# Gate products over 128 partitions and four constant products ahead of the first projection, in an eight-core decoder trunk step

## The chip, the cores and the metric

The kernel runs on all eight cores of one Trainium2 chip. Each core computes its own 64 prompt positions and one or two of the sample tokens, and no core waits for another. The metric is the device time of the slowest core in microseconds (us), and the number given for a kernel is the median of its runs. TensorE (PE in the profile) runs its clock at one of two levels, 1.2 or 2.4 GHz, and the profile lists for every stretch which share of 2.4 GHz was granted.

## What is computed

The reference is one inference step of a two-layer trunk. Layer 0 has gated linear attention (GLA) and retention behind one input projection; layer 1 has a short gated convolution; each is followed by a convolutional feed-forward network (ConvFFN) and every sublayer by a layer norm. The change touches the gate of the GLA part:

```
z = x @ w_in
q_g, k_g, v_g, a_lr, r_g, q_r, k_r, v_r, g_r = jnp.split(z, ...)
log_a = jax.nn.log_sigmoid(a_lr @ w_gate_up + b_gate) / GLA_TAU
o_g, s_gla = chunked_gated_linear_attention(q_g, k_g, v_g, log_a, s_gla)
```

Here x has 1024 features, a_lr has rank 16 and w_gate_up is 16 by 256.

## The kernel before

All weights come from HBM as 99 units of 1 MB (w_units). To keep float32 accuracy on TensorE's faster fp32r passes, every weight unit and every activation is split in two: ScalarE (ACT) copies the leading part (w_hi, line 994), VectorE (DVE) subtracts it for the rest (w_lo, line 1208), and a product is then three passes, hi by hi, lo by hi and hi by lo (lines 620 to 622, function `products`). Some products stay in plain float32, which takes two passes of the array each: the starters, the gate products, the chunk sums (lines 689 and 690) and some ConvFFN outputs (line 842).

The order of the work on every engine up to the first feed-forward network is one list, STEPS, which all engines walk. Each entry of the kind "pre" or "win" is a piece: a tile of up to 128 tokens by 256 columns of the input projection, with eight feature blocks k. `piece` (line 632) writes it.

At the start TensorE runs 28 constant products, ones by ones, into bank 7 of PSUM (lines 866 and 867, STARTERS). Piece 0 then goes in two halves of four blocks. For the first half it waits for the split of x (x_split, DVE line 1217), runs eight narrow products of the low-rank path (`low_pair`, lines 627 and 628), waits at line 647 for the rest of the first half of weight unit 0 (first_lo_made, DVE line 1223), and runs twelve projection passes. The second half does the same with its own waits. The loads behind all this go through SyncE's queue (SP): x in four parts, unit 0 in two, in the order in which they are split.

The low-rank sums of both halves of the tokens land in rows 0 to 31 of PSUM bank 6. ACT copies them to a_lr (line 1018), whose row 32 holds ones, since GpSimd (POOL) set the whole tile to 1.0 at its start (line 560). `up` holds w_gate_up twice and the bias as row 32 (33 rows, loaded by POOL's queue at line 561). So one product over 33 partitions adds hi part, lo part and bias. `gates` (line 670) makes it for the 72 window tokens, `gate_pre` (line 677) for one chunk of 128 prefix tokens. Both are called from inside piece 3: `gates` behind its block 0, and the four `gate_pre` behind blocks 1 to 4, so that gate products in plain float32 alternate with projection passes.

Behind piece 3 TensorE works through further pieces, the chunk sums of `suffix` (line 683, from 128 partitions), the score tree, the states, and the retention output (`ret_out`, line 795); then come the output projection, two ConvFFN and the short convolution.

Of the kernel before, what the change touches and what calls it, by code (L numbers as in the profile page):

```python
# [27 lines left out]
P = 128  # L28
# [4 lines left out]
T = 512  # L33
# [16 lines left out]
GH, GDK, DV, RH, RDK = 4, 64, 128, 4, 128  # L50
GG = GH * GDK // P
RANK = 16
# [223 lines left out]
def build(nc, x_slots, x_rows, w_low, w_units, gate_up, vecs_in, tabs_in, masks_in, gla_in, ret_in, ln_rows, ret_rows, gla_row,  # L276
# [4 lines left out]
    def sem(name):  # L281
        if name not in made:
            made[name] = ctx.enter_context(nc.semaphore(name))
        return made[name]
# [5 lines left out]
    def sb(name, shape, dt=F32, offset=None):  # L290

        n = int(np.prod(shape[1:])) * (1 if dt == U8 else 4)
        o = at[0] if offset is None else offset
        if offset is None:
            at[0] += n + -n % 64
        assert at[0] <= base + room, (name, at[0] - base - room)
        return nc.alloc_sbuf_tensor_at(name, shape, dt, offset=o)

    def bc(a, dim, n):
        a = a.unsqueeze(dim)  # L300
        return a.broadcast_to([*a.shape[:dim], n, *a.shape[dim + 1:]])

    with ctx:
# [14 lines left out]
        start = at[0]  # L318
# [11 lines left out]
        start = at[0]  # L330
# [14 lines left out]
        mask_words = sb("mask_words", [P, LEVELS + 1, NT], F32, at[0])  # L345
        hm_hi, hm_lo = sb("hm_hi", [P, KD, NT], F32R), sb("hm_lo", [P, KD, NT], F32R)
        masks = sb("masks", [P, LEVELS + 1, NT], U8)
        up = sb("up", [2 * RANK + 1, GH * GDK])
        ones = sb("ones", [P, P])
        a_lr = sb("a_lr", [2 * RANK + 1, T])  # L350
        v_tok = sb("v_tok", [P, 3, 256])
        la_win, cum = sb("la_win", [P, GG, TP]), sb("cum", [P, GG, TP])
        gate_w = sb("gate_w", [P, GG, NT])
# [36 lines left out]
        ps = ctx.enter_context(nc.psum_tensor("ps", [P, 8, 512], F32))  # L390
# [5 lines left out]
        def vec(name, i=0, n=1):  # L396
            o, _ = VEC[name]
            return vecs[:, o + i:o + i + n]
# [24 lines left out]
        STARTERS = 28  # L423
# [21 lines left out]
        def wait_piece(e, *key):  # L445

            n = next(m for p, m in piece_no.items() if p[:-1] == key)
            e.wait_ge(piece_free[n % PROJ], n // PROJ + 1)
# [53 lines left out]
        def wait_split(e, n):  # L502

            if n in PLAIN:
                e.wait_ge(loaded[RAW_SLOT[n]], 16 * turn_of(RAW_SLOT, n))
            else:
                e.wait_ge(lo_made, splits_up_to(n))

        def parts(n, k):

            return (a.rearrange("p (k c) -> p k c", k=k) for a in (lead_of(n), low(n)))
# [46 lines left out]
        @block.gpsimd  # L558
        def _(e):
            e.memset(a_lr[:, :], 1.0).then_inc(sem("a_cleared"), 1)  # L560
            e.dma_start(up[:, :], gate_up).then_inc(sem("up_loaded"), 16)
            e.memset(la_win[:, :, :], 0.0)
            e.memset(k_g[:, :, :], 0.0)
            e.memset(q_g[:, :, :], 0.0)
            e.memset(dk[:, :, :], 0.0)
            e.memset(sc_g[:, :, :], 0.0)
            e.memset(q_gd[:, :, :, :], 0.0)
            e.memset(q_rd[:, :, :, :], 0.0)
            e.memset(k_t[:, :, :, :], 0.0)
            e.memset(q_t[:, :, :, :], 0.0).then_inc(sem("cleared"), 1)  # L570

            e.wait_ge(sem("vecs_loaded"), 16)
            o, n = VEC["ffn_past0"][0], DEPTH * 2 * NU * NSAMP
            m = 2 * KD * NSAMP
            e.dma_start(past_out[:, 0:n], vecs[:, o:o + n]).then_inc(sem("stored"), 16)
            e.dma_start(past_out[:, n:n + m], vec("sc_past", 0, m)).then_inc(sem("stored"), 16)

            e.wait_ge(sem("state_added"), 2 * NC)
            for j in range(2):
                e.dma_start(ret_g[:, j, :], ret_rows[j].partition_broadcast(NT)).then_inc(sem("ret_rows_loaded"), 16)  # L580

            e.wait_ge(sem("gla_row_loaded"), 16)
            for j in range(2):
                wait_piece(e, "win", "r_g", j)
            e.tensor_tensor(z_r["r_g"][:, :, :], z_r["r_g"][:, :, :], bc(gla_g[:, :], 1, GH), ALU.mult).then_inc(sem("gla_gained"), 1)
            e.wait_ge(sem("ret_rows_loaded"), 32)
            for j in range(2):
                wait_piece(e, "win", "g_r", j)
            for j in range(2):
                e.tensor_tensor(ret_g[:, j, :], ret_g[:, j, :], z_r["g_r"][:, :, :].rearrange("p h v -> p (h v)"), ALU.mult).then_inc(sem("ret_gained"), 1)  # L590
            e.wait_ge(sem("f_g_made"), 1)
            e.dma_start(gla_new, f_g[:, :, :, :]).then_inc(sem("stored"), 16)
            def load_rows(n):
                if n:
                    e.wait_ge(sem("x_tok_made"), 2 * n)
                e.dma_start(rows[:, 0, :], ln_rows[n, 0].partition_broadcast(NT)).then_inc(sem("rows_loaded"), 16)
                e.dma_start(rows[:, 1, :], ln_rows[n, 1].partition_broadcast(NT)).then_inc(sem("rows_loaded"), 16)


            e.wait_ge(piece_done, len(pieces))  # L600
            load_rows(0)

            e.wait_ge(sem("f_r_made"), NV)
            e.dma_start(ret_new, f_r[:, :, :, :]).then_inc(sem("stored"), 16)
            load_rows(1)
            e.wait_ge(sem("last_made0"), NQ)
            e.dma_start(last0, last[0][:, :, :]).then_inc(sem("stored"), 16)
            load_rows(2)
            e.wait_ge(sem("lastc_made"), N_GROUPS)
            e.dma_start(last_c, lastc[:, :, :]).then_inc(sem("stored"), 16)  # L610
            load_rows(3)
            e.wait_ge(sem("last_made1"), NQ)
            e.dma_start(last1, last[1][:, :, :]).then_inc(sem("stored"), 16)
            e.wait_ge(sem("stored"), 7 * 16)

        @block.tensor
        def _(e):
            def products(out, hi, lo, wh, wl, start, stop):

                e.matmul(out, hi, wh, start=start, stop=False)  # L620
                e.matmul(out, lo, wh, start=False, stop=False)  # L621
                return e.matmul(out, hi, wl, start=False, stop=stop)  # L622

            def low_pair(half, k):

                c = slice(half * XHALF, (half + 1) * XHALF)
                e.matmul(ps[0:2 * RANK, 6, c], low_parts[:, k, :], xp_hi[:, half, k, :], start=k == 0, stop=False, skip_group_check=True)
                mm = e.matmul(ps[0:RANK, 6, c], low_parts[:, k, 0:RANK], xp_lo[:, half, k, :], start=False, stop=k == KD - 1, skip_group_check=True)
                if half and k == KD - 1:
                    mm.then_inc(sem("low_summed"), 1)  # L630

            def piece(n, un, c0, n_rows):
                if n:
                    wait_split(e, un)
                if n >= PROJ:
                    e.wait_ge(piece_free[n % PROJ], n // PROJ)
                wh, wl = parts(un, KD)
                for k in range(KD):
                    if n in (0, 2) and k % XK == 0:
                        e.wait_ge(sem("x_split"), n + k // XK + 1)  # L640
                    if n == 0 and k % XK == 0:
                        if k == 0:
                            e.wait_ge(sem("low_split"), 1)
                        for kk in range(k, k + XK):
                            low_pair(0, kk)
                        if k == 0:
                            e.wait_ge(sem("first_lo_made"), 1)
                        else:
                            wait_split(e, un)
                    if n == 2 and k == XK:  # L650
                        for kk in range(XK, KD):
                            low_pair(1, kk)
                    if n == 2 and k < XK:
                        low_pair(1, k)
                    c = slice(c0 % XHALF, c0 % XHALF + n_rows)
                    mm = products(ps[0:n_rows, n % PROJ, 0:UC], xp_hi[:, c0 // XHALF, k, c], xp_lo[:, c0 // XHALF, k, c], wh[:, k, :], wl[:, k, :],
                                  k == 0, k == KD - 1)
                    if n == 3 and k == 0:
                        gates()
                    if n == 3 and 0 < k <= NC:  # L660
                        gate_pre(k - 1)
                mm.then_inc(piece_done, 1)

            def win(name, j, un):
                piece(piece_no[("win", name, j, un)], un, WIN0, NT)
# [197 lines left out]
                    "turn_ret": turn_ret, "ret_scores": ret_scores, "turn_keys_g": turn_keys_g, "state": state, "gla_out": gla_out, "gla_inc": gla_inc,  # L863
                    "ret_begin": ret_begin, "ret_out": ret_out, "ret_inc": ret_inc, "turn_mix": turn_mix, "mix_out": mix_out}
            e.wait_ge(sem("ones_made"), 1)
            for i in range(STARTERS):
                e.matmul(ps[:, 7, 0:P], ones[:, :], ones[:, :], start=True, stop=True)
            for s in STEPS:
                if s[0] in todo:
                    todo[s[0]](*s[1:])  # L870
# [854 lines left out]
```

## Time and profile before

| what | us |
|---|---|
| median of three runs (437.01 to 448.32) | 438.4 |
| the profiled execution, its own time | 440.14 |
| its span, first to last instruction of the slowest core (core 0) | 438.2 |
| span of the quickest core (core 6) | 432.2 |
| TensorE busy in the span of core 0 | 416.3 |
| VectorE busy | 350.1 |
| ScalarE busy | 264.7 |

The profiled execution has 1.9 us outside its span. The times of instructions and the stretches named below count from the start of a core's span. A TensorE row names the contraction rows and the columns held in the array as 33*128, and what streams through as 33x256; a plain float32 product stands as two such rows (x2). A row's time in brackets is the idle time of its engine just before it, with what ended it.

### The profile page before, as it was taken

To read this page: it belongs to the slowest core of one execution; us is meant where nothing else is said; L and a number is where in the kernel's file an instruction comes from. 1 tells how busy PE (TensorE), PEld (TensorE's weight loads), DVE (VectorE), ACT (ScalarE), POOL (GpSimd) and SP (SyncE) were. 2 spreads that over 40 slices of the span, in tenths; PEclk is the share of its full clock that TensorE was granted. 3 is DMA by queue.
4 is the path that set the end of the run, shared out by engine and by line. 5 is a ranking of instruction groups with operands and counts; after the bars stand their busy time and mean duration, and the time that the engine had idled before them with its cause. 6 is when DMAs were issued, how large, how long until landed. Compare 5 with 4: busy or idle time off the path is not lost.

```text
span 438.2 us, 6434 instructions; the slowest of 8 cores (432.2 to 438.2 us)
## 1 busy us (share of the span) xinstructions
PE 416.3 (95%) x2458; PEld 301.9 (69%) x2458; DVE 350.1 (80%) x642; ACT 264.7 (60%) x334; POOL 17.7 (4%) x35
## 2 busy tenths in 40 slices
PE   8899999999999999989999999999989999999993
PEld 8779999999999865656556554666755656556550
DVE  1545966687653689999998797989999999999965
ACT  2538532432435564798577767487745997687740
POOL 4000100000120000100000000000000000000000
PEclk9888999999999999999999999999999999999997
DMA  7996931330608999999999999999999999999600
GB/s 168 350 335 180 334 103 49 98 123 8 187 1 245 299 335 340 360 273 335 340 342 340 338 348 335 315 337 342 331 344 304 353 337 336 352 340 337 230 11 25
DMA packets 17712, 114.60 MB, mean 262 GB/s; under 512 B 2189, under 2 KB 2453, under 8 KB 5010
## 3 DMA queue, kind: packets, MB, share of 16 engines
q1 hardware_dynamic: 16306, 109.94, 76.2%
q0 software_dynamic: 1376, 4.26, 2.9%
q8 instruction: 19, 0.31, 0.3%
q14 instruction: 11, 0.09, 0.1%
HBM read 112.35 MB, written 1.84 MB: 261 GB/s over the span
## 4 chain that ended last, share of the span: by engine, by line
PE 53%; DVE 31%; DMA 11%; ACT 3%; issue 2%; SPq 0%; ACTq 0%; DVEq 0%
PE ps L620 14%; PE ps L622 13%; PE ps L621 13%; DVE w_lo L1208 12%; DMA w_raw<-w_units 7%; DVE late_lo L1208 6%; DMA late_raw<-w_units 4%; PE ps L842 4%; DVE x_tok L1486 1%; ACT w_hi L994 1%; DVE u L1522 1%; DVE xn L1482 1%; DVE u L1518 1%; PE ps L757 1%; PE ps L679 1%
## 5 line engine op out<-in xcount | busy, mean ns | idle before, releaser
L1208 DVE TENSOR_TENSOR w_lo<-w_raw,w_hi 128x2048 fp32r<-128x2048 f32 x57 | 129.0, 2285 | 25.7 <-ACT w_hi L994 25.7
L994 ACT ACTIVATE w_hi<-w_raw 128x2048 fp32r<-128x2048 f32 x57 | 108.4, 1914 | 22.2 <-DMA w_raw<-w_units 22.0
L620 PE MATMUL ps<-w_hi,xp_hi 128*128 128x256 f32 (+1 forms) x280 | 82.9, 296 | 1.7 <-DVE w_lo L1223 1.7
L621 PE MATMUL ps<-w_hi,xp_lo 128*128 128x256 f32 (+1 forms) x280 | 80.3, 287 | 0.0
L622 PE MATMUL ps<-w_lo,xp_hi 128*128 128x256 f32 (+1 forms) x280 | 80.3, 287 | 0.0
L620 PE MATMUL ps<-w_hi,x_hi 128*72 128x512 f32 (+1 forms) x140 | 54.7, 391 | 1.8 <-ACT u_tok L1139 1.1
L620 PEld LDWEIGHTS ps<-w_hi,xp_hi 128*128 128x128 f32 (+1 forms) x280 | 52.0, 186 | 5.3 <-issue 2.5
L622 PE MATMUL ps<-w_lo,x_hi 128*72 128x512 f32 (+1 forms) x148 | 55.6, 376 | 0.0
L621 PE MATMUL ps<-w_hi,x_lo 128*72 128x512 f32 (+1 forms) x140 | 53.2, 380 | 0.0
L621 PEld LDWEIGHTS ps<-w_hi,xp_lo 128*128 128x128 f32 (+1 forms) x280 | 52.2, 186 | 0.0
L622 PEld LDWEIGHTS ps<-w_lo,xp_hi 128*128 128x128 f32 (+1 forms) x280 | 52.1, 186 | 0.0
L1208 DVE TENSOR_TENSOR late_lo<-late_raw,w_hi 128x2048 fp32r<-128x2048 f32 x14 | 31.8, 2284 | 2.0 <-ACT w_hi L994 2.0
L994 ACT ACTIVATE w_hi<-late_raw 128x2048 fp32r<-128x2048 f32 x14 | 26.7, 1917 | 7.3 <-DMA late_raw<-w_units 7.3
L620 PEld LDWEIGHTS ps<-w_hi,x_hi 128*72 128x72 f32 x140 | 19.8, 141 | 14.4 <-issue 2.4
L1139 ACT ACTIVATE u_tok<-ps,tabs 72x512 f32<-72x512 f32 (+1 forms) x30 | 19.2, 648 | 15.6 <-PE ps L622 11.0
L620 PE MATMUL ps<-w_hi,h_hi 128*72 128x512 f32 x60 | 24.2, 403 | 4.6 <-DVE h_lo L1539 3.4
L620 PE MATMUL ps<-late_hi,x_hi 128*72 128x512 f32 (+1 forms) x76 | 28.5, 376 | 0.0
L622 PEld LDWEIGHTS ps<-w_lo,x_hi 128*72 128x72 f32 x148 | 20.9, 141 | 11.0
L1162 ACT ACTIVATE u<-ps,vecs 128x72 f32<-128x72 f32 x88 | 28.5, 403 | 0.0
L621 PE MATMUL ps<-late_hi,x_lo 128*72 128x512 f32 (+1 forms) x76 | 28.0, 369 | 0.0
L621 PEld LDWEIGHTS ps<-w_hi,x_lo 128*72 128x72 f32 x140 | 19.8, 141 | 11.2 <-issue 0.9
L622 PE MATMUL ps<-late_lo,x_hi 128*72 128x512 f32 (+1 forms) x68 | 25.9, 381 | 0.0
(254 smaller groups left out, 677.6 us busy)
## 6 DMA issues: line engine op xcount, KB each, us to landing
w_raw<-w_units SPq DMA_DIRECT2D x72, 1024.0 KB, 16.0
late_raw<-w_units SPq DMA_DIRECT2D x27, 1024.0 KB, 17.5
rows<-ln_rows POOLq DMA_DIRECT2D x8, 288.0 KB, 11.9
xp_raw<-x_slots SPq DMA_DIRECT2D x4, 512.0 KB, 10.7
w_raw<-w_units SPq DMA_DIRECT2D x2, 512.0 KB, 10.3
tabs<-tabs_in SPq DMA_DIRECT2D x1, 817.0 KB, 17.2
ret_new<-f_r POOLq DMA_DIRECT2D x1, 768.0 KB, 10.4
ss_r<-ret_in SPq DMA_DIRECT2D x1, 512.0 KB, 10.1
```

Of the source, the lines that this page charges most:

```text
L620: e.matmul(out, hi, wh, start=start, stop=False)
L621: e.matmul(out, lo, wh, start=False, stop=False)
L622: return e.matmul(out, hi, wl, start=False, stop=stop)
L679: mm = e.matmul(ps[:, 3 + c // 2, (c % 2) * 256:(c % 2) * 256 + 256], a_lr[:, c * P:(c + 1) * P], up[:, :], start=True, stop=True)
L757: mm = e.matmul(ps[:, 4, i * DV:(i + 1) * DV], kr_tok[:, c, i * RDK:(i + 1) * RDK], v, start=(c == 0 and i == 0), stop=(c == LAST), skip_g ...
L842: mm = e.matmul(ps[0:NT, ACCUM[i], :], h[:, kk + f, :], w[:, f, i * HALF:(i + 1) * HALF], start=kk + f == 0, stop=kk + f == NF - 1)
L994: e.activation(lead_of(n), raw(n), ACT.Copy).then_inc(hi_made, 1)
L1139: e.activation(u_tok[:, r % 4, 0:tiles * P], ps[0:NT, ROWS[r % 2], 0:tiles * P], ACT.Copy, scale=tab("is_token", NT)).then_inc(rows_copied, 1)
L1162: e.activation(u[:, i % 3, f, :], b[:, f, :], ACT.Identity, bias=vec("ffn_w%d" % l, 3 * NU + 4 * i + f), scale=vec("ffn_w%d" % l, 2 * NU + ...
L1208: e.tensor_tensor(low(n), raw(n), lead_of(n).bitcast(F32), ALU.subtract).then_inc(lo_made, 1)
L1482: link(e.scalar_tensor_tensor(xn[:, s], xn[:, s], ln_mean[:, 0:1], rows[:, 0, s], ALU.subtract, ALU.mult))
L1486: e.scalar_tensor_tensor(x_tok[:, s], xn[:, s], rstd[:, 0:1], rows[:, 1, s], ALU.mult, ALU.add).then_inc(sem("x_tok_made"), 1)
```

## The change

`a_lr` and `up` become tiles of 128 partitions in place of 33. POOL sets all of `up` to zero ahead of loading its 33 rows, waits for that, and then issues the load; a_lr's added rows keep the 1.0 of the memset. The gate products read all 128 rows, and the added ones contribute 1.0 times 0. Second, the loop of the starters becomes a function, and four more of these products stand in piece 0, between the first eight low-rank products and the wait for first_lo_made.

```
-        up = sb("up", [2 * RANK + 1, GH * GDK])
+        up = sb("up", [P, GH * GDK])
         ones = sb("ones", [P, P])
-        a_lr = sb("a_lr", [2 * RANK + 1, T])
+        a_lr = sb("a_lr", [P, T])
...
             e.memset(a_lr[:, :], 1.0).then_inc(sem("a_cleared"), 1)
-            e.dma_start(up[:, :], gate_up).then_inc(sem("up_loaded"), 16)
+            e.memset(up[:, :], 0.0).then_inc(sem("up_cleared"), 1)
+            e.wait_ge(sem("up_cleared"), 1)
+            e.dma_start(up[0:2 * RANK + 1, :], gate_up).then_inc(sem("up_loaded"), 16)
...
+            def constant(times):
+
+                for i in range(times):
+                    e.matmul(ps[:, 7, 0:P], ones[:, :], ones[:, :], start=True, stop=True)
+
...
                         if k == 0:
+                            constant(4)
                             e.wait_ge(sem("first_lo_made"), 1)
...
-            for i in range(STARTERS):
-                e.matmul(ps[:, 7, 0:P], ones[:, :], ones[:, :], start=True, stop=True)
+            constant(STARTERS)
```

On TensorE, at the end of the first low-rank products (lines 627 and 628) and the start of the projection of piece 0 (lines 620 to 622), the program stood like this before:

```order
L627 MATMUL ps<-xp_hi,low_parts 32x256
L628 MATMUL ps<-xp_lo,low_parts 16x256
L620 MATMUL ps<-w_hi,xp_hi 128x256
L621 MATMUL ps<-w_hi,xp_lo 128x256
L622 MATMUL ps<-w_lo,xp_hi 128x256
```

At the same place, where the new line numbers are two higher, it stands like this now:

```order
L629 MATMUL ps<-xp_hi,low_parts 32x256
L630 MATMUL ps<-xp_lo,low_parts 16x256
L637 MATMUL ps<-ones 128x128 x4
L622 MATMUL ps<-w_hi,xp_hi 128x256
L623 MATMUL ps<-w_hi,xp_lo 128x256
L624 MATMUL ps<-w_lo,xp_hi 128x256
```

Four constant products have come between them; nothing else on TensorE has changed its place, and the gate products keep theirs inside piece 3.

On POOL, at the start of its program, where la_win, k_g and q_g are tiles that it clears for later, the rows were these:

```order
L560 MEMSET a_lr 33x512
L561 DMA up<-gate_up 33x256
L562 MEMSET la_win 128x256
L563 MEMSET k_g 128x256
L564 MEMSET q_g 128x256
```

Now they are these:

```order
L560 MEMSET a_lr 128x512
L561 MEMSET up 128x256
L563 DMA up<-gate_up 33x256
L564 MEMSET la_win 128x256
L565 MEMSET k_g 128x256
L566 MEMSET q_g 128x256
```

The load of up and every memset behind it have moved back by one memset and the wait for it.

## Rows read from the trace of the kernel before

**Rows 1.** The profile's page: span, granted clock and DMA share in 40 slices.

```profile
span 438.2 us, 6434 instructions; the slowest of 8 cores (432.2 to 438.2 us)
...
PEclk9888999999999999999999999999999999999997
DMA  7996931330608999999999999999999999999600
```

**Rows 2.** Spans and mean granted clock of four of the cores.

```profile
core 0: 438.2 us, clock 0.982
core 1: 435.7 us, clock 0.988
...
core 5: 436.4 us, clock 0.984
core 6: 432.2 us, clock 0.994
```

**Rows 3.** Core 0 by stretches: length, PE, PEld, DVE, ACT, POOL busy, PEclk, DMA share, GB/s.

```profile
13.00:14.00 1.00, 0.91 (x4) 0.91 (x5) 0.06 (x2) 0.94 (x1) 0.00 (x0) 0.50 1.06 406
...
16.00:17.00 1.00, 1.00 (x10) 0.83 (x8) 0.88 (x2) 0.56 (x1) 0.00 (x0) 0.85 0.92 315
...
26.60:29.90 3.30, 3.30 (x17) 2.22 (x17) 2.51 (x2) 1.07 (x3) 0.00 (x0) 1.00 0.97 340
30.00:36.70 6.70, 6.70 (x24) 5.18 (x24) 1.29 (x2) 3.27 (x6) 0.00 (x0) 0.50 0.56 194
...
423.80:430.60 6.80, 6.80 (x16) 2.00 (x14) 3.04 (x11) 1.61 (x2) 0.38 (x1) 1.00 0.03 13
```

**Rows 4.** Timeline of core 0, gate products, first chunk sum, retention output: start, us, what.

```profile
26.47 0.66 PE L674 MATMUL ps<-a_lr,up 33*128 33x72 f32 x4
...
27.61 0.70 PE L679 MATMUL ps<-up,a_lr 33*128 33x256 f32 x2
...
53.30 0.60 PE L689 MATMUL ps<-la_pre,tabs 128*128 128x256 f32 x2
...
148.76 1.04 PE L799 MATMUL ps<-s_r,q_rd 128*72 128x128 f32 x8
```

**Rows 5.** The same places in the timeline of core 6.

```profile
24.62 0.66 PE L674 MATMUL ps<-a_lr,up 33*128 33x72 f32 x4
...
48.95 0.60 PE L689 MATMUL ps<-la_pre,tabs 128*128 128x256 f32 x2
...
144.41 1.04 PE L799 MATMUL ps<-s_r,q_rd 128*72 128x128 f32 x8
```

**Rows 6.** Timeline of core 0, piece 0.

```profile
11.81 1.22 DVE L1223 TENSOR_TENSOR w_lo<-w_raw,w_hi 128x1024 fp32r<-128x1024 f32 x1 [1.64 <-ACT w_hi L1005]
...
13.09 0.58 PE L620 MATMUL ps<-w_hi,xp_hi 128*128 128x256 f32 x1 [1.74 <-DVE w_lo L1223]
...
15.25 1.23 DVE L1223 TENSOR_TENSOR w_lo<-w_raw,w_hi 128x1024 fp32r<-128x1024 f32 x1
...
16.98 0.28 PE L620 MATMUL ps<-w_hi,xp_hi 128*128 128x256 f32 x1
```

**Rows 7.** Timeline of core 0, the last starters.

```profile
7.79 2.17 PE L867 MATMUL ps<-ones 128*128 128x128 f32 x18
```

**Rows 8.** Timeline of core 6, the first projection pass.

```profile
12.48 0.39 PE L620 MATMUL ps<-w_hi,xp_hi 128*128 128x256 f32 x1 [0.24 <-DVE w_lo L1223]
```

**Rows 9.** Timeline of core 1, the first low-rank product of the second half.

```profile
16.11 0.42 PE L627 MATMUL ps<-xp_hi,low_parts 128*32 128x256 f32 x1 [3.07 <-DVE xp_lo L1217]
```

**Rows 10.** Core 1 by stretches, the gate products and what follows; columns as above.

```profile
24.50:38.00 13.50, 13.50 (x81) 10.96 (x79) 6.09 (x5) 8.03 (x13) 0.00 (x0) 0.87 0.84 287
```

**Rows 11.** Groups of POOL, first 60 us: count, busy us, mean ns, idle before.

```profile
L560 POOL MEMSET a_lr<- 33x512 f32 x1 | 0.5, 517 | 0.3 <-POOLq L1686 0.3
...
L562 POOL MEMSET la_win<- 128x256 f32 x1 | 0.3, 338 | 0.0
```

**Rows 12.** DMA issues: KB, us from issue to landing.

```profile
up<-gate_up POOLq DMA_DIRECT2D x1, 33.0 KB, 6.7
```

## Prediction

> **What bounds the kernel now.** I read the page first, then the cores, then the stretches of core 0, and at last its timeline beside that of core 6.
>
> The page shows a full clock nearly everywhere: the digits of PEclk are 8 in the second to fourth slice (about 11 to 44 us) and 9 from there to the last slice but one [rows 1]. So whatever the clock costs, it costs it in the first tenth. The view of the cores says that the end follows the clock: core 6 has 0.994 and ends at 432.2 us, core 0 has 0.982 and ends at 438.2, with cores 1 and 5 between [rows 2]. All cores run the same program.
>
> The stretches of core 0 show two drops [rows 3]. The clock is at 0.50 (1.2 GHz) in the row from 13 to 14 us, and is back at 2.4 GHz within the row from 16 to 17 (0.85). Before this fall TensorE had stood idle for 1.74 us, until the rest of the first weights was made [rows 6]. It is at 0.50 again from 30.0 to 36.7. Before this second fall the engine had not stood at all: it was busy 3.30 of the 3.30 us from 26.6 to 29.9, at the full clock, while gate products of 33 contraction rows alternated with projection passes [rows 3, 4]. That plain float32 is not the cause shows near the end, where sixteen float32 passes over 128 rows fill 6.80 us and the clock stays at 1.00 [rows 3].
>
> What the second drop costs is read from two cores. From the first gate product to the first chunk sum core 0 takes 53.30 - 26.47 = 26.83 us [rows 4], core 6, which keeps its clock there, 48.95 - 24.62 = 24.33 [rows 5]. So the price is 2.50 us. And the price lasts: from that chunk sum to the retention output core 0 takes 148.76 - 53.30 = 95.46 us and core 6 takes 144.41 - 48.95 = 95.46 [rows 4, 5]. TensorE alone sets the pace there, and a lag is neither made good nor grows. From the retention output to the end of the span it is 289.4 us on core 0 and 287.8 on core 6 [rows 2, 4, 5]: the DMA engines are busy nine tenths or more in those slices [rows 1], yet a late core does not catch up. A microsecond won before 149 us is thus worth about one at the end.
>
> **The gate products.** There are two products for the window and four for the chunks, twelve passes. Their count, columns and places stay; only the contraction rows go from 33 to 128. A pair of passes of 256 columns takes 0.70 us with 33 rows and 0.60 with 128 in the chunk sums [rows 4], so I put the change of duration at nothing; the bounds are four pairs by 0.10 us, 0.4 either way. What I expect to go is the drop: 128 rows of float32 did not bring the clock down in the row near the end, 33 did. The gain is 2.50 us at most and 0 if the clock falls all the same; I take 2.50, since the row of the 128-row passes is the nearest.
>
> The row shows the clock falling behind an engine without a gap. The Trainium skill (TensorE: Matmul & The Clock Gate, "Why this matters for your kernels") says that drops in the middle of a kernel are avoided by leaving no long idle gaps on TensorE. By that rule alone, padding an engine that is already busy would change nothing, and the sum below would keep only its second term; the trace speaks against it here, for the engine was busy 3.30 of 3.30 us. It is the first rival below.
>
> **The four constants.** Nine starters, eighteen passes, took 2.17 us at the full clock [rows 7], so one costs 0.24 and four cost 0.96 us. On core 0 they lie inside the idle 1.74 us, which DVE's w_lo ends at 11.81 + 1.22 = 13.03 whatever TensorE does [rows 6]. Their cost there is nothing. If they keep the clock up, the twelve projection passes behind 13.09 run at double pace, but then the second half is late next: its weights are made only at 15.25 + 1.23 = 16.48, and the pass that needs them started at 16.98 [rows 6]. With the 0.06 us from DVE's end to TensorE's start (13.03 to 13.09), 16.98 could become 16.54. The gain is 0.44 us. The bounds: from the first projection pass to the first gate product core 0 takes 26.47 - 13.09 = 13.38 us, core 6 takes 24.62 - 12.48 = 12.14 [rows 4 to 6, 8], so at most 1.24; and below nothing on a core with a short wait, as core 6 with 0.24 us, where the four run 0.96 - 0.24 = 0.72 us past it [rows 8]. Core 6 is 6.0 us ahead of the slowest, so that 0.72 does not reach the metric. I take 0.44.
>
> On core 1 the long wait is a different one, 3.07 us ahead of the second half's low-rank products, for x [rows 9]. The constants stand before the other wait and don't fill this one, so I expect a first drop to stay on cores of that kind.
>
> **POOL.** The memset of a_lr keeps its 512 columns and so, I take it, about its 517 ns; the memset of up has the shape of la_win's and costs about its 338 [rows 11]. Its load issues some 0.4 us later, wait included, and so do the memsets queued behind it. The load takes 6.7 us to land [rows 12] and is wanted at 26.47 [rows 4]; the cleared tiles are wanted later still. A slack of more than 10 us hides it; without that cover it would cost 0.4. Nothing is added.
>
> **The sum.** For core 0: -2.50 - 0.44 + 0 = -2.94 us, so its span goes from 438.2 to 435.3, and the profiled execution from 440.14 to 437.2. Core 1 keeps its first drop, but its 0.87 over the 13.50 us of the gates [rows 10] is 13.50 x 0.13 / 0.5 = 3.5 us at half clock, which at core 0's price (2.50 us for the 6.7 at 0.50) is worth 1.3: from 435.7 to 434.4 [rows 2]. Core 5 starts from 436.4 with nearly core 0's mean clock and needs only 1.1 us off to end no later than core 0; I count on that. So about 435.3 is the slowest span. The profiled execution lay 1.7 us above the median of the runs shown; I take the same 2.9 off the median: 438.4 - 2.9 = 435.5. That is 0.7%, well within the 2% that a measurement of this kernel can tell from no change.
>
> **Rivals.**
>
> More than forecast: core 0's last 289.4 us become 287.8 as on core 6, and the first drop gives 1.24 in place of 0.44. That is 435.5 - 1.6 - 0.8 = 433.1; with all of core 0's lag on core 6 gone it would be 438.4 - 6.0 = 432.4. For it: all other things on the two cores are equal to 0.01 us for 95 us. Against it: waits for x as on core 1 stay.
>
> Rows do not count: the clock falls at the gates as before, since they are float32 passes alternating with projection passes, which the padding leaves as it is. Only 0.44 is won, and 438.0 results. For it: the float32 passes near the end are not interleaved with others. Against it: no other busy stretch of core 0 between 40 us and the end shows a fall in the page's digits.
>
> The gain is hidden: the transfers behind 149 us, busy at nine tenths and more, set the end, and the 2.94 us turn into waits for weights. Then it stays at 438.4. For it: the DMA digits. Against it: core 6 arrives 4.4 us earlier at the retention output and is 6.0 earlier at the end.
>
> Slower, by the same transfers: the drops now spread the cores (cores 0 and 6 lie 4.35 us apart at the retention output); without them all eight would come to the weight-bound part nearly together and draw on HBM at the same moments, and the last 289.4 us of the slowest core stretch. The place is from the retention output on; it decides from a growth of 2.94 us upward. With 4 us, two and a half times the 1.6 by which cores 0 and 6 now differ there, the time is 438.4 - 2.9 + 4.0 = 439.5. For it: core 0's longer tail. Against it: cores 0 and 6 reach that part 4.35 us apart and differ by only 1.6 in it, so where a core stands beside the others has little to say.
>
> **How the numbers follow.** The forecast has 0.58, with a range of its own from 434 to 437; more than forecast 0.15; rows do not count 0.12; hidden 0.08; slower 0.07. The range goes from 432.4, the end without any lag, to 439.5, the price of the slower case. 2% are 429.6 and 447.1, and none of the cases reaches these; 0.03 on each side is left for what I have not thought of, 0.94 for within 2%.
>
> **What would show it.** Right: a clock of 1.00 through the gate products and the pieces behind them on every core, and 24.3 us from the first gate product to the first chunk sum on all of them; the wait ahead of the first projection filled by eight passes of about 0.12 us; a first drop left only on cores that wait for the second half of x; still 95.46 us to the retention output. Wrong: a clock of 0.50 behind the gates, which falls for the rows; a tail behind the retention output well above 289 us, which is the transfers; a core whose first projection pass starts late behind the constants and which is the slowest, which would be their price.

## The result and the profile after

The changed kernel takes 433.87 us (median of four runs, 433.59 to 447.28), the kernel before 437.9 in the same comparison (median of four). The ratio is 0.9901 with a 95% interval of 0.9880 to 0.9921, so the change wins 1.0%, about 4 us: less than 2%, but clear of no change. Some executions of every kernel, one on each side here, were some per cent longer with a lowered clock on a group of cores; the ratios leave these out, and a run with too few others has no ratio.

The profiled execution of the changed kernel took 433.6 us. Its page answers to [rows 1]:

```profile
span 431.8 us, 6451 instructions; the slowest of 8 cores (429.8 to 431.8 us)
...
PEclk9899999999999999999999999999999999999998
```

The cores now end within 2.0 us of each other, where they were 6.0 apart, and one 8 is left in the second slice. These are spans and clocks of the cores of [rows 2], and of core 4, now the slowest:

```profile
core 0: 431.6 us, clock 0.997
core 1: 431.3 us, clock 0.993
...
core 4: 431.8 us, clock 0.992
core 5: 431.0 us, clock 0.993
core 6: 429.8 us, clock 0.997
```

Core 0 by stretches, columns as in [rows 3]: the two stretches of the first drop, and the gate products with what follows.

```profile
13.00:14.00 1.00, 1.00 (x8) 1.00 (x9) 0.14 (x1) 0.82 (x1) 0.00 (x0) 1.00 1.04 397
16.00:17.00 1.00, 0.26 (x3) 0.00 (x0) 1.00 (x1) 0.93 (x1) 0.00 (x0) 1.00 1.11 352
24.50:38.00 13.50, 13.16 (x105) 12.67 (x103) 7.88 (x7) 10.27 (x13) 0.00 (x0) 1.00 1.00 334
```

Both drops are gone there. All eight cores have 1.00 from 24.5 to 38 us; before it was six of eight that had less. Now the timeline of core 0, which answers to [rows 4], with the projection passes behind one pair of gate products:

```profile
26.62 0.56 PE L682 MATMUL ps<-a_lr,up 128*128 128x72 f32 x4
...
27.42 0.59 PE L687 MATMUL ps<-up,a_lr 128*128 128x256 f32 x2
27.66 0.47 PE L622 MATMUL ps<-w_hi,xp_hi 128*128 128x256 f32 x1
27.97 0.28 PE L623 MATMUL ps<-w_hi,xp_lo 128*128 128x256 f32 x1
28.09 0.28 PE L624 MATMUL ps<-w_lo,xp_hi 128*128 128x256 f32 x1
28.20 0.59 PE L687 MATMUL ps<-up,a_lr 128*128 128x256 f32 x2
...
49.33 0.60 PE L697 MATMUL ps<-la_pre,tabs 128*128 128x256 f32 x2
...
144.79 1.04 PE L807 MATMUL ps<-s_r,q_rd 128*72 128x128 f32 x8
```

From the first gate product to the first chunk sum it is 49.33 - 26.62 = 22.71 us, where core 0 took 26.83 and core 6, at the full clock, 24.33 [rows 4, 5]. All eight cores show 22.70 or 22.71. That is 1.6 us less than the prediction's best case, and the reason can be seen by setting the rows beside core 6 of the kernel before, whose clock was full too:

```profile
25.76 0.70 PE L679 MATMUL ps<-up,a_lr 33*128 33x256 f32 x2
26.39 0.39 PE L620 MATMUL ps<-w_hi,xp_hi 128*128 128x256 f32 x1
26.61 0.28 PE L621 MATMUL ps<-w_hi,xp_lo 128*128 128x256 f32 x1
26.73 0.29 PE L622 MATMUL ps<-w_lo,xp_hi 128*128 128x256 f32 x1
26.94 0.70 PE L679 MATMUL ps<-up,a_lr 33*128 33x256 f32 x2
```

From one gate pair to the next it was 26.94 - 25.76 = 1.18 us, now 28.20 - 27.42 = 0.78 (0.79 behind the next two), 0.39 us less. The first projection pass follows 0.63 us behind the start of a 33-row pair, and 0.24 behind the start of a 128-row pair; the pair follows the last projection pass at 0.21 us, now at 0.11. The rows' own durations (0.70 and 0.59) hide this, since they overlap with what comes next. The weight loads (PEld) show it, for the first pair and the pass behind it on core 6 of the kernel before, then on core 0 now:

```profile
25.76 0.29 PEld L679 LDWEIGHTS ps<-up,a_lr 33*128 33x128 f32 x2
26.38 0.19 PEld L620 LDWEIGHTS ps<-w_hi,xp_hi 128*128 128x128 f32 x1 [0.33 <-issue]
```

```profile
27.30 0.31 PEld L687 LDWEIGHTS ps<-up,a_lr 128*128 128x128 f32 x2
27.64 0.19 PEld L622 LDWEIGHTS ps<-w_hi,xp_hi 128*128 128x128 f32 x1
```

With 33 rows the pair's weights are loaded only as the pair itself starts (25.76), and the next load stands 0.33 us of idle time behind. With 128 rows the load starts 0.12 us ahead of its pair (27.30 against 27.42), beside the pass before it. Below, going from 128 rows to fewer and back is called a change of rows. The Trainium skill (TensorEngine Tiling (Array Packing), "Key Properties") says that a change of the array's tiling mode drains the engine. If a product of 33 rows among products of 128 is such a change, the trace agrees, with 0.39 us for going there and back. Which row counts pay it is tested below.

From the chunk sum to the retention output it is 144.79 - 49.33 = 95.46 us, the 95.46 of [rows 4, 5]. Behind that core 0 takes 431.6 - 144.79 = 286.8 us, where it took 289.4.

### The profile page after: what moved, and what is told of

Read it like the earlier page. It is cut to its first block, busy times and chain, and to the rows that moved or that the text cites. A ratio compares the mean times of both kernels' runs of the same rounds, so it can differ in the third digit from the quotient of the medians.

```text
span 431.8 us, 6451 instructions; the slowest of 8 cores (429.8 to 431.8 us)
## 1 busy us (share of the span) xinstructions
PE 412.1 (95%) x2466; PEld 300.1 (69%) x2466; DVE 349.9 (81%) x642; ACT 263.8 (61%) x334; POOL 18.0 (4%) x36
## 4 chain that ended last, share of the span: by engine, by line
PE 57%; DVE 35%; issue 3%; ACT 3%; DMA 2%; SPq 0%; ACTq 0%; DVEq 0%
PE ps L622 14%; PE ps L623 14%; PE ps L624 14%; DVE w_lo L1215 13%; DVE late_lo L1215 7%; PE ps L850 6%; DMA xp_raw<-x_slots 2%; DVE u L1529 2%; DVE u L1525 1%; DVE x_tok L1493 1%; DVE xn L1489 1%; DVE ln_stats L1481 1%; DVE xn L1480 1%; ACT w_hi L1001 1%; PE ps L765 1%
## 5 line engine op out<-in xcount | busy, mean ns | idle before, releaser
L622 PE MATMUL ps<-w_hi,h_hi 128*72 128x512 f32 x60 | 24.1, 402 | 4.9 <-DVE h_lo L1546 3.9
## 6 DMA issues: line engine op xcount, KB each, us to landing
w_raw<-w_units SPq DMA_DIRECT2D x72, 1024.0 KB, 13.8
late_raw<-w_units SPq DMA_DIRECT2D x27, 1024.0 KB, 14.2
rows<-ln_rows POOLq DMA_DIRECT2D x8, 288.0 KB, 11.3
ss_r<-ret_in SPq DMA_DIRECT2D x1, 512.0 KB, 12.7
```

## The experiments

The questions were: which of the two parts of the change wins the time, whether rows or passes bring the clock down and cost the extra 0.39 us, what an idle wait at the start does, and whether filling more waits gives more. Ratios are to the kernel before on the same chip. The chips of these runs were slower than the first (the kernel before had medians of 440.6 to 441.9 us there), so their times are not set beside 433.87, and the traces carry the argument. "Stretch" is again from the first gate product to the first chunk sum.

**e1_pad_only and e11_pad_again: the padding alone.**

```
                         if k == 0:
-                            constant(4)
                             e.wait_ge(sem("first_lo_made"), 1)
```

> The changed kernel without its four constant products. Theory (the padding does nearly all): 22.7 us from the first gate product to the first chunk sum on all eight cores, no clock of 0.50 there, a clock of 0.50 between 12 and 20 us on two to five cores as in the kernel before, and a time 0 to 1.5 us above the changed kernel's 433.9, so 434 to 435.4. Rival (the constants carry a good part): over 436.

> The changed kernel without its constants once more, timed. Theory (the padding does nearly all): 0.989 to 0.994 of the kernel before, like the changed kernel's 0.9901 and 0.9924 within their intervals; first-wait falls on one or two of eight cores. Rival (the constants carry a good part): 0.995 or above.

The stretch was 22.70 to 22.71 us on all cores of e1_pad_only and 22.70 to 22.78 in e11_pad_again, with no clock below 1.00 from 24.5 to 38 us on any of the sixteen. e1_pad_only has no ratio; two runs stood at 436.69 and 437.19 us, above the 434 to 435.4 expected, on a chip where the kernel before took 440.6. e11_pad_again gave 0.9912 (0.9885 to 0.9939), which the theory had asked for. The clock fell before 20 us on one of eight cores in e1_pad_only, fewer than expected, and on three of eight in e11_pad_again: one behind the first wait, as expected, and two where the second half of x is waited for.

**e2_const_only: the four constants alone.**

```
                         if k == 0:
+                            for i in range(4):
+                                e.matmul(ps[:, 7, 0:P], ones[:, :], ones[:, :], start=True, stop=True)
                             e.wait_ge(sem("first_lo_made"), 1)
```

> The kernel before with only the four constant products in the first wait. Theory: the gate stretch is again 24.3 us where the clock holds and 25.3 to 27 where it falls, on most cores; the clock falls before 20 us on fewer than four cores; 436.5 to 437.9. Rival (the first wait is what mattered, the gates only seemed slow): 434 to 435 and a gate stretch below 24.3.

The ratio was 0.9979 (0.9956 to 1.0002). The stretch was 25.3 to 27.05 us, for the clock fell at the gates on all eight cores; two of them by stretches:

```profile
core 0: us, PE busy (x) PEld busy (x) DVE busy (x) ACT busy (x) POOL busy (x), PEclk, DMA share, GB/s
24.50:38.00 13.50, 13.50 (x69) 11.11 (x68) 7.51 (x6) 8.08 (x13) 0.00 (x0) 0.75 0.93 306
...
core 1: us, PE busy (x) PEld busy (x) DVE busy (x) ACT busy (x) POOL busy (x), PEclk, DMA share, GB/s
24.50:38.00 13.50, 13.50 (x82) 11.12 (x81) 5.90 (x5) 8.25 (x11) 0.00 (x0) 0.87 0.93 311
```

TensorE is busy through all 13.50 us, and yet the clock is at 0.75 and 0.87. So the constants are not what heals the gates, and the time that they win by themselves cannot be told from nothing.

**e3_rows64 and e4_rows96: other row counts.** Both are the changed kernel with 64 or 96 in place of P:

```
-        up = sb("up", [P, GH * GDK])
+        up = sb("up", [64, GH * GDK])
...
-        a_lr = sb("a_lr", [P, T])
+        a_lr = sb("a_lr", [64, T])
```

> The changed kernel with the gate products over 64 partitions in place of 128. Theory A (a product over 64 rows or fewer is put on a part of the array, and going to it and back costs a fixed time): starts of the gate products 1.18 us apart as with 33 rows, a stretch of 24.3 us or more, and the clock falling on some cores. Theory B (the cost shrinks with each row added): between 0.79 and 1.18 us apart, near 1.05.

> The changed kernel with the gate products over 96 partitions. Theory A (only 64 rows or fewer are put on a part of the array): 0.79 us apart and 22.7 us of stretch as with 128, and no clock of 0.50. Theory B (the cost shrinks with each row): near 0.92 us apart and about 23.2 us.

Core 1 of the 64-row kernel, then core 0 of the 96-row kernel, both at the full clock:

```profile
25.88 0.29 PEld L687 LDWEIGHTS ps<-up,a_lr 64*128 64x128 f32 x2
25.88 0.70 PE L687 MATMUL ps<-up,a_lr 64*128 64x256 f32 x2
27.07 0.70 PE L687 MATMUL ps<-up,a_lr 64*128 64x256 f32 x2
28.24 0.70 PE L687 MATMUL ps<-up,a_lr 64*128 64x256 f32 x2
```

```profile
26.32 0.31 PEld L687 LDWEIGHTS ps<-up,a_lr 96*128 96x128 f32 x2
26.44 0.59 PE L687 MATMUL ps<-up,a_lr 96*128 96x256 f32 x2
27.23 0.59 PE L687 MATMUL ps<-up,a_lr 96*128 96x256 f32 x2
28.01 0.60 PE L687 MATMUL ps<-up,a_lr 96*128 96x256 f32 x2
```

With 64 rows the pairs are 1.18 us apart and the stretch 24.31 on the seven cores whose clock held; with 96 they are 0.79 apart and the stretch is 22.70 (23.43 on one core, which waits for weights at 40 us). The weight loads part likewise: with 64 rows the load starts with its pair, with 96 it starts 0.12 us ahead. The price is a step between 64 and 96, as theory A had it, not one that shrinks with each row. The Trainium skill (TensorEngine Tiling (Array Packing), "Available Configurations") lists divisions of the array into parts of 32 and of 64 rows beside the whole of 128. The step fits that, if up to 64 rows are put on a part of the array and 96 on all of it; no run here shows the division itself.

The clock behaved otherwise. With 96 rows it fell at the gates on none of eight cores. With 64 it fell on core 0 alone, at 27.91 us, and stayed at 0.50 for 13.7 us. There, and on no other core of that kernel, TensorE had stood idle shortly before:

```profile
26.58 0.36 PE L622 MATMUL ps<-w_hi,xp_hi 128*128 128x256 f32 x1 [1.15 <-ACT kg_tok L1046]
```

So whether the wait or the rows brought it down on that core is open. On the other seven TensorE is busy throughout and the clock holds. With 33 rows, the same spacing and no idle time it fell on twenty of twenty-four cores (the kernel before twice and e2_const_only). So the two effects of the narrow product are separate: 64 rows pay the full price of the change of rows, and yet no fall there is shown to come from them. The lost 0.39 us by itself is not what brings the clock down.

**e5_grouped33: fewer changes of rows.** The kernel before, 33 rows, with its four chunk products in one row:

```
-                    if n == 3 and 0 < k <= NC:
-                        gate_pre(k - 1)
+                    if n == 3 and k == 1:
+                        for c1 in range(NC):
+                            gate_pre(c1)
```

> The kernel before (33 rows, no added constants) with its four chunk gate products in one row behind block 1 of piece 3, in place of one behind each of blocks 1 to 4. Theory (the lost 0.39 us belongs to each change from 128 rows to 33 and back): three such changes fewer, so 24.33 - 3 x 0.39 = 23.2 us of gate stretch on cores whose clock holds, and starts of the products 0.43 us apart. Rival (each 33-row product is itself slower): 24.3 us as before.

On the four cores whose clock held the stretch was 22.87 to 22.88 us, core 7 among them:

```profile
24.06 0.66 PE L675 MATMUL ps<-a_lr,up 33*128 33x72 f32 x4
25.20 1.99 PE L680 MATMUL ps<-up,a_lr 33*128 33x256 f32 x8
...
29.37 0.28 PE L620 MATMUL ps<-w_hi,xp_hi 128*72 128x256 f32 x1
...
46.93 0.60 PE L690 MATMUL ps<-la_pre,tabs 128*128 128x256 f32 x2
```

Core 6 of the kernel before, at the full clock too, shows these rows at the start of the next piece and behind it:

```profile
31.09 0.28 PE L620 MATMUL ps<-w_hi,xp_hi 128*72 128x256 f32 x1
...
37.15 0.34 PE L620 MATMUL ps<-w_hi,xp_hi 128*72 128x256 f32 x1 [0.30 <-DVE w_lo L1208]
```

From the first gate product to the next piece it takes 29.37 - 24.06 = 5.31 us in place of 31.09 - 24.62 = 6.47: three changes fewer saved 1.16 us, 0.39 each, where 1.17 was expected. The rival, that each 33-row product is slow in itself, is out. The whole stretch is shorter by more (24.32 - 22.88 = 1.44 us), since the wait of 0.30 us for weights at 37.15 is missing on the four cores. On the other four the clock fell at or behind the group and the stretch was 24.1 to 24.2 us. Padding is the better of the two, since it removes all the changes and keeps the clock; where the clock holds it saves only 0.17 us more of the stretch, for in the changed kernel a wait of 0.34 us for weights is back at that place.

**e9_long_wait_bare and e10_long_wait_filled: an idle wait made long, empty and filled.** The first wait is for all of unit 0, and TensorE then stands idle for 4.0 to 6.6 us in the empty kernel; e10_long_wait_filled has `constant(20)` in front of it.

```
                         if k == 0:
-                            constant(4)
-                            e.wait_ge(sem("first_lo_made"), 1)
+                            wait_split(e, un)
```

> The changed kernel without its four constants, and with the first wait made longer: piece 0 waits for the rest of the whole unit 0 (both halves) before its first projection pass, so that every core stands idle some 3 to 5 us there. Theory (an idle stretch brings the clock down): a clock of 0.50 for 3.4 us or more between 11 and 21 us on six to eight cores, and more than 12.2 us from the first projection pass to the first gate product on those. Rival (the clock falls there by chance of the start, wait or no wait): one to three cores, as with the short wait.

> As e9_long_wait_bare, with twenty constant products (4.5 to 4.8 us) in the lengthened wait. Theory: no clock of 0.50 before 21 us on any core but one whose fall lies ahead of the constants, and an earlier gate start than in e9_long_wait_bare by 1 to 2 us beside the same start of the first projection pass. Rival: as many falls as in e9_long_wait_bare.

Core 3 of the empty and of the filled kernel, the two microseconds in the wait and the six around the first projection pass (16.72 and 16.18 us):

```profile
12.00:14.00 2.00, 0.00 (x0) 0.00 (x0) 0.38 (x1) 0.93 (x1) 0.00 (x0) 1.00 0.98 389
15.00:21.00 6.00, 4.28 (x20) 3.82 (x21) 3.59 (x4) 2.52 (x3) 0.00 (x0) 0.50 1.06 293
```

```profile
12.00:14.00 2.00, 2.00 (x20) 2.00 (x19) 0.57 (x2) 1.25 (x2) 0.00 (x0) 1.00 1.01 410
15.00:21.00 6.00, 5.13 (x43) 4.81 (x43) 3.57 (x3) 2.12 (x2) 0.00 (x0) 1.00 1.02 298
```

The clock fell on eight of eight cores with the wait empty and on none with it filled. From the first projection pass to the first gate product it took 13.25 to 14.54 us with it empty and 11.85 to 11.87 with it filled. So constants in a wait do hold the clock, and here they are worth 1.4 to 2.7 us for a core behind the wait. In the real kernel the wait is shorter and the rest is hidden by the wait for the second half.

The profiled executions together say what the four constants reach. Falls that begin in or behind the first wait, with no other wait between (12.9 to 14.5 us), are on seven of forty cores without the constants (the kernel before twice, e1, e5, e11) and on none of forty-eight with them (the changed kernel twice, e2, e3, e4, e6). One more, in e4_rows96, begins at 11.7, ahead of where they stand on that core. Falls in or behind a wait for the second half (15.0 to 17.6 us) are on four of forty without and six of forty-eight with. The constants mend their own wait and no other.

**e6_late_warm and e7_all_waits: more waits filled, on top of the change.** Three cores of the changed kernel let the clock fall near 315 us. This is core 1 there, where TensorE waits 2.14 us for the last part of the short convolution and then works at 0.50:

```profile
313.00:316.00 3.00, 0.86 (x4) 0.35 (x3) 2.83 (x11) 1.91 (x1) 0.56 (x1) 1.00 0.97 320
316.30:319.50 3.20, 3.20 (x9) 1.81 (x8) 2.77 (x3) 0.00 (x0) 0.00 (x0) 0.50 1.00 364
```

```
+                    if j == N_GROUPS + SC_LAG - 1:
+                        keep_warm(4, TURNED[1])
                     e.wait_ge(h_ready, N_MIXOUT + h_splits(GROUP["sc"] + j - SC_LAG))
```

> The changed kernel with four float32 products of 256 columns (0.22 us each) in the last wait of the short convolution, near 313 us, where three of eight cores let the clock fall. Theory: no clock of 0.50 between 300 and 330 us on any core, and the stretch from the retention output to the end is 286.7 to 287.0 us on cores that are otherwise undisturbed, in place of 287.9; the slowest core gains 0 to 1 us against the changed kernel. Rival (the clock there is hidden by transfers): the fall goes and the stretch stays near 287.9.

No core fell between 300 and 330 us. On the cores that ended earliest the stretch behind the retention output was 286.7 us, as on the changed kernel's cores without that fall (286.7 to 287.4), where the three with it took 287.9 to 288.1. So the fall costs a core about 1.2 us. But three more cores of e6_late_warm took 288.1 to 288.3 us without a fall, with waits of 0.9 to 1.3 us for x_tok (the layer norm's output) that the quickest do not have, and the slowest, without a fall too, took 291.7. The ratio was 0.9923 (0.9886 to 0.9960), the same as that of the changed kernel beside it:

> The changed kernel itself, on the same chip as the others of this group, as their base. Expected: 0.988 to 0.992 of the kernel before, gate stretch 22.71 us on all cores, a fall of the clock near 315 us on two to four cores and before 20 us on none to two.

The changed kernel gave 0.9924 (0.9887 to 0.9962), a little above the 0.988 to 0.992 expected; the stretch at the gates was 22.70 to 22.77 us, one core fell near 318 us (fewer than expected) and two near 271, none before 20.

e7_all_waits adds four constants ahead of the second half's wait:

```
+                    if n == 0 and k == XK:
+                        constant(4)
                     if n in (0, 2) and k % XK == 0:
                         e.wait_ge(sem("x_split"), n + k // XK + 1)
```

> As e6_late_warm, with four more constant products ahead of the wait for the second half of x in piece 0. Theory: no clock of 0.50 before 20 us on any core, a core with a wait of about 2 us there gains 1.2 us, a core with none loses up to 0.9; against e6_late_warm the time is within 0.7 us either way. Rival (a fall before 20 us is harmless): no difference in the gate's start between cores with and without it.

It has no ratio, but up to the first gate product its trace can be read. No core fell before 20 us. From the first projection pass to the first gate product it took 12.7 to 13.0 us on the five cores without a second wait left, where the four such cores of e8_after_again took 12.0 to 12.5; some 0.5 us less; part of that may be a short wait that the added constants filled, the rest is their cost. The other three took 13.8 to 14.2. The six cores with the four constants that let the clock fall at the second wait took 15.5 to 15.9, so such a core could win 1.5 to 2 us (an estimate from these figures). Which of the two counts for more in the time is left open.

**e12_before_again: the kernel before once more.** It has no edit.

> The kernel before itself, for a second look at eight cores. Expected: gate stretch 24.3 us where the clock holds and 25.3 to 27 where it falls, on five to eight cores; falls before 20 us on one to four cores; 95.45 us from the first chunk sum to the retention output.

The stretch was 24.3 us on the two cores whose clock held and 25.3 to 27.1 on six. Falls before 20 us came on two cores. From the chunk sum to the retention output it was 95.45 or 95.46 us on seven cores and 95.86 on one.

## Why the prediction was right, and where its sum was not

The forecast was 435.5 us with a range of its own from 434 to 437; measured were 433.87, inside the whole range (432.4 to 439.5) and just below the forecast's own. It gave 2.9 us of gain and it was 4.0. For core 0, from whose rows the sum was made, it was further off: its span fell by 438.2 - 431.6 = 6.6 us in place of 2.94, 4.1 at the gates and 2.6 behind the retention output, with nothing won at the first wait. The profiled executions differ by 6.5 us (440.14 to 433.6), the medians by 4.0, for the one before had lain 2.2 above its median of four. So that the forecast's time came within 2 us, with three sizes missed, is in part luck.

*The gate's clock.* Right, and shown. The fall is gone with 128 rows (and with 96) on every core; it stays with the constants alone. The rival that rows do not count and the passes do is out: the pattern of float32 and projection passes is the same in the changed kernel. The rule of the Trainium skill that was weighed there (TensorE: Matmul & The Clock Gate, "Why this matters for your kernels") is to leave no long idle gaps. The trace agrees for the first wait made long (a fall on eight cores empty, on none filled); at the gates TensorE was busy throughout and the clock fell all the same.

*The gate's duration.* This is the step that failed: "I put the change of duration at nothing; the bounds are four pairs by 0.10 us, 0.4 either way". It measured -1.6 us on every core, clock or no clock (24.32 to 22.71), four times the bound. I had read the price of a 33-row pair from its own row (0.70 against 0.60), where it should have been read from start to start, 1.18 us for a pair and three projection passes: 0.39 of that is the change of rows. On core 0 the whole term became -4.1 in place of -2.5.

*The first wait.* The term was -0.44 with bounds of 0 to 1.24. On core 0 no gain shows: the gate began at 26.62 us after 26.47 before, although the first drop was gone. What was named as late next, the weights of the second half, was late: the pass that needs them started at 17.11 us behind a wait of 0.85, after 16.98 before; ACT had to wait 0.92 us for their load to land. By itself the part gave 0.9979, an interval that reaches to no change. The constants took 1.05 us for four on core 0, where 0.96 was worked out. A first drop stayed on core 4, which waited 1.88 us for the second half of x: the kind of core that was named.

*POOL.* The load of up issued behind its memset and took 9.0 us to land on core 0 in place of 6.7; with the gates at 26.62 nothing waited for it.

*What lasts.* Right up to the retention output: 95.46 us again. Behind it, the rival that hides the whole gain and the slower one are out by the ratio. In the first comparison nothing was lost there: 286.7 to 288.1 us on the eight cores, 286.7 to 289.4 before. On the other chips something may have been: 287.3 to 290.2 us in e8_after_again, and up to 291.0 in e1_pad_only, 291.7 in e6_late_warm and 293.9 in e4_rows96, against 286.9 to 288.0 in e12_before_again and up to 290.9 in e2_const_only. So the sign that was named for the transfers, a tail well above 289 us, showed on single cores, with 33 rows too. Whether it is the transfers of cores that come together, or the chip, was not tried apart. Part of "more than forecast" came true on core 0 (289.4 became 286.8). What core 0 lost there begins with a load that landed late, at 254 us:

```profile
254.42 1.92 ACT L994 ACTIVATE w_hi<-late_raw 128x2048 fp32r<-128x2048 f32 x1 [0.56 <-DMA late_raw<-w_units]
...
257.20 0.42 PE L620 MATMUL ps<-late_hi,h_hi 128*72 128x512 f32 x1 [1.05 <-DVE late_lo L1208]
```

No other core of that execution has such a wait on TensorE there, nor has core 0 of the changed kernel; why the load was late is not settled.

So the size is made up thus: 1.6 us of changes of rows on every core, and the fall of the clock, 1.0 to 2.7 us, on most of them. In the three executions profiled with the 33-row products in their old places the slowest core is one with nearly the longest fall (stretches of 26.8 to 27.0 us), so both together could be over 4 us there. That some of this is lost as other cores, with a late second half of x, become the slowest, is seen in one execution (core 4) and otherwise argued.

## What to carry to other kernels

Where a product over few partitions stands among products over 128, pad it with zero rows to 96 or 128 (nothing between 64 and 96 was tried): here that won 1.6 us of changes of rows and kept the clock at 2.4 GHz. Read what such a product costs from start to start of its neighbours at the full clock, not from its own duration. Filling an idle wait on TensorE with constant products holds the clock behind it, but is worth something only where the next wait does not take the time back.

## What I had not expected

A product over 64 rows pays the same 0.39 us as one over 33, and one over 96 pays nothing (1.18, 1.18 and 0.79 us apart). The clock parts elsewhere: with TensorE busy all the time it fell on twenty of twenty-four cores at 33 rows, on none of seven at 64 and on none of eight at 96. Added rows that hold ones times zero were enough for that.
